# A hybrid decoder layer on 8 cores: another order of the first loads, squares and fp32 transposes, and another place for the output weights and the seam's residual adds

### What does this kernel compute?

```python
def _trunk(x, pos, s_a, s_b, s_c, ...):          # DEPTH is 1
    h = _rmsnorm(x, w_norm1)
    mix, sa, sb = _token_mix(h, pos, s_a, s_b, w_in, lb, norm_a, norm_b, w_out)
    x = x + mix                                   # first residual add
    h = _rmsnorm(x, w_norm2)
    ff, sc = _conv_ffn(h, s_c, w_ffn_in, conv_w, conv_b, w_ffn_out)
    x = x + ff
    return _rmsnorm(x, w_norm_f), sa, sb, sc

def _token_mix(...):
    proj = h @ w_in                               # 1024 -> 8 x 512: qa fa ia ga qb kb vb gb
    f = lb + (1 - lb) * sigmoid(fa)               # HGRN2 group: 4 heads
    oa = rmsnorm(hgrn2(qa, 1 - f, log(f), ia, s_a)) * silu(ga)
    ob = groupnorm(retention(rope(qb), rope(kb), vb, s_b)) * silu(gb)
    return concat(oa, ob) @ w_out                 # 1024 -> 1024

def _conv_ffn(...):
    up = h @ w_up                                 # 1024 -> 5632, then a causal conv of width 3
    return (silu(g) * u) @ w_down                 # 2816 -> 1024
```

### What was edited?

The same work is done, in another order at some places:

- SyncE requests the bf16 constants (`cbf`) ahead of the third tile of x, and the tables and rope rows only when block FA of `w_in` has landed.
- GpSimd requests both halves of `w_out` as soon as block GB of `w_in` has landed, ahead of `rp(2)`, `mvp(0)` and `Sdec(1)`; before, it did so behind them and behind the arrival of the sample state `Sin[1]`.
- TensorE does the fp32 transposes `q32T` ahead of `Pvb(0)`, in the loop's first pass `Pq(3)` ahead of `Py(0)`, and `Pu(15)` ahead of `Pog(14)` at the seam.
- ScalarE does the first two squares and the first scaling of x ahead of the small tanh of the lower bounds; VectorE does `hTx(0)` inside the steps for those bounds.
- At the seam, all of `onx(15)` is in slot 8 (before: slots 8 and 9), and the residual adds `x1x(14)`, `x1x(16)`, `x1x(15)` are in slots 3, 7 and 11 (before: 4, 8, 12).

```diff
@@ sync
             e.dma_start(out=small[:], in_=small_d).then_inc(l_small, 16)
+            e.dma_start(out=cbf[:], in_=cbf_d).then_inc(l_cbf, 16)
             load_x(2)
-            e.dma_start(out=cbf[:], in_=cbf_d).then_inc(l_cbf, 16)
+            e.wait_ge(l_win[FA], 16)
             e.dma_start(out=tab[:], in_=tab_d).then_inc(l_tab, 16)
@@ pool
             rp(0)
             rsx(3)
+            e.wait_ge(l_win[GB], 16)
+            load_wout(0)
+            load_wout(1)
             rp(2)
             mvp(0)
             Sdec(1)
-            e.wait_ge(l_sin[1], 16)
-            load_wout(0)
-            load_wout(1)
             esc(0)
@@ tensor
             Pqk(0)
+            q32T()
             Pvb(0)
-            q32T()
             Pvb(1)
@@ tensor, the loop over i
                 Prk(i)
+                if i == 3:
+                    Pq(i)
                 Py(k1, 0)
                 Py(k1, 1)
                 Pu(k)
-                Pq(i)
+                if i > 3:
+                    Pq(i)
                 Po(k)
@@ tensor, tail
                 elif c == 2:
+                    Pu(15)
                     Pog(14)
-                    Pu(15)
@@ scalar
-            e.wait_ge(d_cst, 1)
-            e.activation(out=cst[:, 28:32], in_=cst[:, 24:28], func=AF.Tanh, scale=0.5).then_inc(a_cst, 1)
             sqx(0)
             sqx(1)
             xnx(0)
+            e.wait_ge(d_cst, 1)
+            e.activation(out=cst[:, 28:32], in_=cst[:, 24:28], func=AF.Tanh, scale=0.5).then_inc(a_cst, 1)
             sqx(2)
@@ scalar, tail
                 elif c == 8:
-                    onx(15, range(4))
-                elif c == 9:
-                    onx(15, range(4, 8))
+                    onx(15)
@@ vector
+            hTx(0)
             e.wait_ge(a_cst, 1)
             e.tensor_scalar(out=c0, ...)
             e.tensor_scalar(out=c1, ...)
-            for i in range(3):
-                hTx(i)
+            hTx(1)
+            hTx(2)
@@ vector, tail
                 elif c == 3:
                     Sadd(15)
-                elif c == 4:
                     x1x(14)
...
-                elif c == 8:
+                elif c == 7:
                     x1x(16)
...
-                elif c == 12:
+                elif c == 11:
                     x1x(15)
```

### Where does the old version spend its time?

One profiled execution on the slowest core, in us unless ns is written; L12 is line 12 of the kernel. 1 busy time (PEld: TensorE's weight loads), 2 busy tenths in 40 slices (PEclk: granted clock), 3 DMA queues, 4 the chain that ended last, 5 costly groups with the idle time before them and its releaser, 6 DMA issues.

```text
span 918.9 us, 20292 instructions; the slowest of 8 cores (915.4 to 918.9 us)
## 1 busy us (share of the span) xinstructions
PE 875.9 (95%) x5992; PEld 474.6 (52%) x5992; DVE 619.0 (67%) x1089; ACT 511.4 (56%) x1139; POOL 380.2 (41%) x728
## 2 busy tenths in 40 slices
PE   2997899999999999999899999999999999999997
PEld 2654566666666666644444554445544445444443
DVE  1765477777777777767677358884488865788722
ACT  3355477777777777577664245563355634465411
POOL 5025456555444444483443234443244433344400
PEclk9998899999999999999999999999999999999999
DMA  9998536433343344599999621001320012300013
GB/s 174 167 190 157 133 97 143 98 109 109 108 109 108 110 109 108 120 165 182 170 190 164 192 90 64 1 1 56 107 92 1 1 50 78 116 7 2 3 46 115
DMA packets 33209, 92.85 MB, mean 101 GB/s; under 512 B 3536, under 2 KB 9936, under 8 KB 33104
## 3 DMA queue, kind: packets, MB, share of 16 engines
q1 hardware_dynamic: 25776, 63.77, 23.4%
q0 software_dynamic: 7328, 27.79, 19.8%
HBM read 88.68 MB, written 30.65 MB: 130 GB/s over the span
## 4 chain that ended last, share of the span: by engine, by line
PE 79%; DMA 9%; DVE 4%; issue 3%; ACT 2%; POOL 2%; DVEq 0%; POOLq 0%; ACTq 0%; SPq 0%
PE ps L1268 25%; PE ps L1228 17%; PE ps L908 17%; PE ps L1086 6%; DMA RA_win<-w_in 4%; PE ps L900 3%; PE ps L889 3%; DMA RA_wfi<-w_fi 2%; DMA RA_wout<-w_out 2%; PE ps L1240 2%; DVE cc L1951 1%; ACT cc L1599 1%; DVE cc L1954 1%; PE ps L1023 1%; PE ps L1051 1%
## 5 line engine op out<-in xcount | busy, mean ns | idle before, releaser
L1268 PE MATMUL ps<-h2T,RA_wfi 128*128 128x512 bf16 x1280 | 281.6, 379 | 2.1 <-DVE cc L1954 1.2
L1268 PEld LDWEIGHTS ps<-h2T,RA_wfi 128*128 128x128 bf16 x1280 | 122.8, 98 | 156.7 <-issue 14.8
L908 PE MATMUL ps<-RA_win,hT 128*128 128x512 bf16 x816 | 189.0, 379 | 1.8 <-DMA RA_win<-w_in 1.8
L1951 DVE SCALAR_TENSOR_TENSOR cc<-ps,convw,cc 128x511 f32<-128x511 f32 x176 | 131.1, 745 | 51.6 <-ACT carry L1604 50.3
L1228 PE MATMUL ps<-Wfo,actT 128*128 128x512 bf16 x704 | 159.9, 379 | 0.0
L1954 DVE SCALAR_TENSOR_TENSOR cc<-ps,convw,cc 128x510 f32<-128x510 f32 x176 | 131.7, 748 | 19.0 <-DVE cc L1951 0.9
L1599 ACT ACTIVATE cc<-ps,convw 128x512 f32<-128x512 f32 x176 | 132.5, 772 | 20.9 <-PE ps L1268 15.8
L844 POOL TENSOR_TENSOR actT<-cc,sgl 128x512 bf16<-128x512 f32 x88 | 102.0, 1161 | 56.7 <-DVE cc L1954 47.0
L908 PEld LDWEIGHTS ps<-RA_win,hT 128*128 128x128 bf16 x816 | 76.0, 98 | 83.9 <-issue 6.0
L1552 ACT ACTIVATE sgl<-cc 128x512 bf16<-128x512 f32 x88 | 55.4, 630 | 113.0 <-POOL cc L825 93.9
L1228 PEld LDWEIGHTS ps<-Wfo,actT 128*128 128x128 bf16 x704 | 67.1, 98 | 72.7
(11 more groups left out here) (186 smaller groups left out, 1333.5 us busy)
## 6 DMA issues: line engine op xcount, KB each, us to landing
RA_wfi<-w_fi POOLq DMA_DIRECT2D x10, 1024.0 KB, 21.6
X<-x SPq DMA_DIRECT2D x18, 512.0 KB, 5.5
x1s<-X SPq DMA_DIRECT2D x17, 512.0 KB, 3.3
X<-x1s SPq DMA_DIRECT2D x17, 512.0 KB, 3.5
RA_win<-w_in POOLq DMA_DIRECT2D x8, 1024.0 KB, 27.2
Sin<-ss SPq DMA_DIRECT2D x16, 512.0 KB, 5.7
nss<-Sin SPq DMA_DIRECT2D x16, 512.0 KB, 5.2
y<-X SPq DMA_DIRECT2D x16, 512.0 KB, 2.6
```

Source lines behind the costliest of these rows:

```text
L908: ins = e.matmul(bank(bk), lhsT=hT[i % 3][:, k, :], rhs=Win[:, m, k, :], start=k == 0, stop=k == 7)
L1268: ins = e.matmul(bank(f % 4), lhsT=w, rhs=h2T[:, :, k, :], start=k == 0, stop=k == 7)
L1951: k = own.mark(e.scalar_tensor_tensor(out=cv[:, 1:512], in0=up[:, 0:511], scalar=w1, in1=cv[:, 1:512], op0=ALU.mult, op1=ALU.add))
```

### What were the times without the change?

| | |
|---|---|
| time, median of 3 | 919.91 us (lowest 919.42) |
| profiled execution, own time | 920.43 us |
| span of its slowest core (core 7) | 918.9 us |
| span of the other cores | 915.4 to 918.5 us |
| TensorE matmul busy | 875.9 us (95% of the span) |
| VectorE busy | 619.0 us (67%) |
| ScalarE busy | 511.4 us (56%) |
| GpSimd busy | 380.2 us (41%) |
| DMA, mean over the span | 101 GB/s |
| granted TensorE clock, mean by core | 0.988 to 0.994 |

### What was expected?

TensorE was taken to bound the kernel, busy 875.9 of 918.9 us. The terms gave 919.9 - 8.0 - 3 = 908.9 us, put at 910.0 as some may come back; range 906.5 to 914.5 us.

### Did it help?

The edit hardly moved the run time (-0.26%).

The changed kernel takes 916.0 us (median of 7 runs) against 918.7 us: ratio 0.9974, 95% interval 0.9962 to 0.9985. It is 2.4 us faster (1.4 to 3.5), where 9.9 us were forecast; 910.0 us was the forecast and 906.5 to 914.5 us its range. One run of each kernel fell in a slower state of one die (1075.3 and 992.2 us); ratio and interval leave it out.

The account below looks back on a forecast made before the run.

Parts of the forecast that it names:

- The whole 8.0 us of the wait for `w_out` come off.: Py(0): request leaves about 10 us earlier, data should be there when Py(0) comes; the whole 8.0 us off.
- sample states were hidden behind the old wait: Loop's next pass: some of the 8.0 us may come back through sample-state transfers; 910 said instead of 908.9 us.
- Its other fear: Early w_out transfers share queues with Sin[1] and Sin[2], delaying the sample readout by the gain; with a longer head, about 919 us.
- At the seam 3 us of 4.9 come off.: Seam: earlier adds close 1.9 us, onx(15) and Pu(15) may shorten the gated waits; 3 us of 4.9 counted.
- In the head nothing is won or lost.: Head: reordering acts around the 34.97 us chain of arriving w_in blocks, not on it; 0, give or take 1 us.
- The price of the two requests on GpSimd is nothing.: GpSimd: requests of 1.55 us delay rp(2), mvp(0) and Sdec(1), whose readers start some microseconds later; nothing counted.

Follow-up runs that it names:

- the seam's part alone: Kernel before plus only Pu(15) ahead of Pog(14), onx(15) whole in slot 8 and the residual adds in slots 3, 7, 11: 918.9 us, ratio 1.0001.
- the head's part alone: Kernel before plus only the reordered constants, tables behind FA, squares ahead of the tanh, hTx(0) ahead of the bounds, q32T ahead of Pvb(0): 919.8 us, ratio 1.0014.

### Why was the prediction wrong?

The main cause: the early request of the output weights, together with the query projection of tile 3 put ahead of the output projection that waits for them, is the whole gain, and a third to a half of what it takes off its own stage comes back behind it. With that part alone the kernel was 3.0 us faster (1.9 to 4.2); the whole change is 2.4 us faster, where 9.9 were forecast. By the stages in the profiles, the forecast missed most at the seam (3 us to be gained, 1.2 lost), next in what comes back behind the early request (1 us foreseen, 3.2 measured), and least in what the request gains (8.0 foreseen, 6.6 measured).

**"The whole 8.0 us of the wait for w_out come off."** This step failed, in its size. Two things went into it.
- The gain itself. The 8.0 us were one core of one execution; the mean over its 8 cores was 7.0 us, and 1.9 us were left in the changed kernel, up to 4.1 in one core. The prediction had the request right (it left 10.0 us earlier) and the arrival wrong: the second half of `w_out` took 23.2 us from issue to landing instead of 18.9, so it landed only 5.7 us earlier. On the other side the old wait cost more than itself, since matmuls behind it ran at half clock (3.57 us for eight instead of 1.89), and the query projection of tile 3 no longer stands behind it. From the first sample update to the third the change takes off 6.6 us. How much of that the query projection's new place is worth was not run by itself.
- What comes back: 2.2 us up to the second transposes of tile 0 and 1.0 us in the loop. ScalarE works in program order and stands there, 10.8 us long, on the sample state of unit 3; the old wait had hidden that. With this one conversion moved behind the norm that TensorE needs, the wait in front of these transposes went in all cores, the loop's stages returned to their old lengths, TensorE reached the seam 2.9 us earlier, and the kernel took 0.9953 of the time before instead of 0.9974. The prediction had seen the danger ("sample states were hidden behind the old wait") and gave it 1 us. Its other fear, that the early transfers delay the sample readout, did not come true: the second sample update follows the first by 3.2 us in the mean, before and changed.

**"At the seam 3 us of 4.9 come off."** This step failed, in its sign. The moved adds did close the two waits of 0.9 and 1.0 us, and the state update put ahead of the readout of tile 14 took 0.4 us off the wait there. But the next thing TensorE needs, the gated readout of tile 15, ends a chain over VectorE's statistics, GpSimd, ScalarE and VectorE, and no moved add is part of it: TensorE gets it 33.3 us after the output projection of tile 14 in both kernels. So the closed waits were added to the one in front of it, 1.5 to 3.2 us. With the seam's part alone the time did not change (ratio 1.0001): six cores passed the seam in 78.1 to 78.2 us instead of 78.6 to 78.8, and two, in which the clock fell, in 79.8. In the whole change it cost 1.2 us, since the single longer wait was followed by matmuls at the lower clock in all 8 cores (24 of them in 7.1 us instead of 4.2 in one core). Doing tile 15's readout scaling in one piece is not to blame: split again, the wait stayed at 3.0 us. With GpSimd's statistics of tile 15 one slot earlier and all else as changed, the wait was 1.8 us, the clock stayed up in all cores, the seam took 76.7 us instead of 79.9, and the kernel 0.9954 of the time before.

The Trainium skill, in "TensorE: Matmul & The Clock Gate", section "HAM oscillation — how this bites in real kernels", tells of a kernel whose waits for data send the array back to its slow clock, so that each wait costs more than it lasts. The traces agree, with 3.57 us for 1.89 behind `w_out` and 6.10 for 3.62 at the seam; they also show that a wait of the same 3.2 us was followed by a slower clock in 2 cores of 8 in one kernel and in 8 of 8 in another.

**"In the head nothing is won or lost."** This held for the stage: the first projection starts 1.6 us earlier in the mean of the profiles (17.6 instead of 19.2 us) and a later one then waits for the next blocks of `w_in`, and the first sample update comes at 70 us with the old head and the new. With the head's part alone the kernel was 1.3 us slower (0.5 to 2.2), which the stages do not explain and which stays open.

**"The price of the two requests on GpSimd is nothing."** The price was not nothing, but it was hidden, which is luck as much as judgement. GpSimd now waits for block GB ahead of the requests (1.3 us in the profiled core), and its multiplies of the sample state, which stand behind the requests in both kernels, start 7.0 us after the first sample update instead of 5.8 (mean of 8 cores). TensorE's wait for the gated readout of tile 0 grew with them, from 0.5 to 1.6 us in the mean, and to the same 1.6 with the early request alone; the last section shows what joins the two. In 7 of 8 cores TensorE still waited for `w_out` behind it, so there the longer wait set nothing.

The direction was right. The sum missed since closed waits were booked as time in full, without asking when the data would land and what TensorE would wait for next.

### What carries over to other kernels?

A wait that is taken away is worth little more than the distance to the next thing that its engine needs. A transfer requested earlier does not land earlier by as much: here 10.0 us at the request were 5.7 at the landing. Before booking a closed wait, take the next one or two instructions of the waiting engine, and see when each of their producers is ready and what stands ahead of it in the producer's own program order; a long wait on another engine that nobody felt (12.8 us of ScalarE here) is the first suspect. Closing short waits ahead of a fixed chain brings little until the chain itself is shortened (at most 0.5 us of 1.9 here), and merging them into one longer wait can bring the slow clock. And read a wait in several cores and profiles: its mean here was 7.0 us where the slowest core's row said 8.0.

### What did the runs show of the hardware?

A multiply of VectorE took 2.39 us instead of 0.70 beside a multiply of GpSimd, and ended 0.55 us after it. The changed kernel's VectorE, then its GpSimd, core 3:

```profile
78.66 2.39 DVE L1779 TENSOR_TENSOR og<-og,sg 128x1024 bf16<-128x1024 bf16 x1 [2.77 <-ACT og L1408]
```

```profile
76.76 3.74 POOL L691 TENSOR_TENSOR Sin<-Sin,ES 128x1024 f32<-128x1024 f32 x2
```

In later passes of the loop this multiply takes 0.70 us. Here it started at 78.66 us (80.13 in core 7 of the kernel before), GpSimd was multiplying until 80.50 us (80.74), and the multiply ended at 81.05 us (81.30): a start 1.5 us earlier brought 0.25 us, and the rest shows as TensorE's longer wait for this readout. In six of the changed kernel's cores the multiply ended 0.54 to 0.55 us after GpSimd's pair. In the other two it was done in 0.69 and 1.09 us while the pair was still under way, and there the pair took 4.2 us instead of 3.74 (as in two of the six). The Trainium skill, in "SBUF — State Buffer", section "SBUF: two separate sides", says that a VectorE operation with two SBUF inputs and a GpSimd operation that reads SBUF hold each other off for a whole instruction; these rows fit that, and no run here took the GpSimd operation away.

The clock did not follow the length of the wait alone. Waits of 1.8 us for the gated readout of tile 15 were followed by full speed in 8 cores of 8, and waits of 3.0 to 3.2 us by slow matmuls in 2 cores of 8 with the seam's part alone, in 6 of 8 with the conversion of unit 3 moved back, in 7 of 8 with tile 15's readout scaling in two pieces again, and in all 8 in the changed kernel. What decides is not settled.
